# One-element activations of Sigmoid, Ln and SiLU ahead of ScalarE's waits in a two-layer hybrid backbone

## The diff under test

`act_touch` issues an activation on one column of a constant (128 partitions, one element each) into a column of a new tile that nothing reads. It has no wait of its own. In each step from step 0 on it is called before the wait of the forget gate's Sigmoid (steps 0 to 13), with Ln before the first pair of state copies (steps 0 to 15), and with SiLU before the wait of the output gate (eight steps).

```diff
+    K.touch = A.tile("touch", [128, 3 * (LAST + 1)])
...
+def act_touch(K, l, s, n, func):
+
+    if s < 0:
+        return
+    at = 3 * s + n
+    K.act.e.activation(out=K.touch[:, at:at + 1], in_=mp(K, "epsD"), func=func).then_inc(*K.S["touch"].up((l, s, n)))
...
     if f is not None:
+        act_touch(K, l, s, 0, AF.Sigmoid)
         act.wait_ge(S["pf"], (l, f))
         if f >= 2:
             act.wait_ge(S["em"], (l, f - 2))
         act.e.activation(out=K.sg_t[f % 2][:], in_=K.ps[K.bank[("F", l, f)]][:], func=AF.Sigmoid).then_inc(*S["sig"].up((l, f)))
     act_fill(K, l, s, 0)
     if b is not None:
+        act_touch(K, l, s, 1, AF.Ln)
         act_states(K, l, b, 0)
...
     if c is not None and second(c):
+        act_touch(K, l, s, 2, AF.Silu)
         act.wait_ge(S["pg"], (l, c))
```

More of the change, by code:

```diff
@@ L194 @@
            "sq_act", "sq_pool", "sq_dve", "stat", "ln", "rstd", "nt", "h_act", "h_pool",
-           "pf", "sig", "k", "lnf", "scan", "e1", "em", "pq", "qp", "kp32", "kp", "kh", "tr", "khT", "zv", "vtm", "vm",
+           "touch", "pf", "sig", "k", "lnf", "scan", "e1", "em", "pq", "qp", "kp32", "kp", "kh", "tr", "khT", "zv", "vtm", "vm",
            "decx", "dz", "dk", "kv", "st0", "st", "sbf", "skb", "stb", "zero", "s0b", "score", "pt", "out", "oacc", "oadd",
```

## The program it belongs to

```python
def log_forget(z, lb):
    return logaddexp(log(lb), log1p(-lb) + log_sigmoid(z))      # log(lb + (1 - lb) * sigmoid(z))

def hgrn_chunk_scan(q, logf, v, s0):                            # chunks of 32 tokens
    kc = -expm1(lf); bcum = cumsum(lf, axis=3); blast = bcum[..., -1:, :]
    chunk_kv = einsum("bhnsk,bhnsv->bhnkv", kc * exp(blast - bcum), vc)
    # S_n = exp(blast) * S_{n-1} + chunk_kv
    o = o_intra + einsum("bhntk,nbhkv->bhntv", qc * exp(bcum), s_starts)

o = o_fw + flip(o_bw)
o = o * rsqrt(mean(o * o) + EPS) * norm_g * silu(g_out)
```

## Baseline

| | |
|---|---|
| time, median | 2733.22 us |
| profiled execution: its time, its span | 2731.24 us, 2730.2 us |
| busy: TensorE, VectorE, ScalarE, GpSimd | 85%, 50%, 36%, 25% of the span |
| chain that ended last, by engine | PE 61%, DVE 19%, issue 10%, ACT 7% |
| granted TensorE clock, mean of that core | 0.949 |

### Its profile

How to read it: one execution, slowest core, us unless ns; L and a number is a source line. 1 busy time by engine, 2 the same in 40 slices (tenths; PEclk the granted TensorE clock), 3 DMA queues, 4 the chain that set the end, 5 groups by cost and what they waited for, 6 DMA issues and landing times.

```text
span 2730.2 us, 35612 instructions; the slowest of 8 cores (2721.8 to 2730.2 us)
## 1 busy us (share of the span) xinstructions
PE 2331.5 (85%) x11809; PEld 1046.9 (38%) x12024; DVE 1357.1 (50%) x1882; ACT 974.5 (36%) x1399; POOL 690.9 (25%) x761
## 2 busy tenths in 40 slices
PE   2487877688999899999987787677899999999997
PEld 1233333233444344444434333333344444444443
DVE  1568876668333612321366887666743362122225
ACT  2666666422222411011147575843222242101111
POOL 2431111057443400000143111103754440000011
PEclk9789988899999999999989998789999999999998
DMA  9111132122313144112261122212231122222224
GB/s 222 39 19 28 25 52 48 30 45 36 89 32 92 25 70 71 34 33 41 71 141 19 19 34 49 51 24 35 47 93 29 39 65 43 43 35 39 39 36 124
DMA packets 36291, 143.55 MB, mean 53 GB/s; under 512 B 13200, under 2 KB 13968, under 8 KB 27408
## 3 DMA queue, kind: packets, MB, share of 16 engines
q0 software_dynamic: 18544, 95.79, 21.0%
q1 hardware_dynamic: 17568, 45.47, 5.3%
HBM read 218.15 MB, written 18.87 MB: 87 GB/s over the span
## 4 chain that ended last, share of the span: by engine, by line
PE 61%; DVE 19%; issue 10%; ACT 7%; DMA 1%; DVEq 1%; POOL 1%; ACTq 0%; another core or an unknown queue 0%; POOLq 0%
PE ps L715 40%; PE ps L1087 11%; DVE acc L1462 5%; PE ps L1045 4%; PE ps L1027 2%; DVE wk L1660 1%; DMA wp<-wt 1%; ACT Sbd L1131 1%; PE ps L612 1%; DVE ntmp L694 1%; DVE PT L1576 1%; DVEq L54 1%; PE ps L794 1%; DVE vm L1400 1%; DVE wk L1668 1%
## 5 line engine op out<-in xcount | busy, mean ns | idle before, releaser
L715 PE MATMUL ps<-h,wp 128*128 128x512 bf16 x6122 | 1460.4, 390 | 203.0 <-POOL h L635 36.3
L715 PEld LDWEIGHTS ps<-h,wp 128*128 128x128 bf16 x6272 | 611.1, 100 | 987.7 <-issue 327.9
L1810 DVE TENSOR_TENSOR act<-ps,sil 128x512 bf16<-128x512 f32 x176 | 121.4, 692 | 482.2 <-PE ps L715 472.9
L1371 ACT ACTIVATE sil<-ps 128x512 f32<-128x512 f32 x176 | 104.6, 597 | 642.3 <-PE ps L715 642.3
L1359 ACT ACTIVATE sg<-ps 128x512 f32<-128x512 f32 x256 | 152.9, 597 | 447.8 <-PE ps L715 315.3
L1087 PE MATMUL ps<-act,wp 128*128 128x512 bf16 x1381 | 304.1, 379 | 5.5 <-DVE act L1810 4.1
L543 POOL DMA_DIRECT2D wp<-wt x120 | 66.4, 554 | 806.3 <-PE ps L715 609.9
L1748 DVE SCALAR_TENSOR_TENSOR x<-ps,mod,x 128x512 f32<-128x512 f32 x192 | 144.1, 751 | 241.8 <-PE ps L1087 191.8
L1087 PEld LDWEIGHTS ps<-act,wp 128*128 128x128 bf16 x1408 | 137.5, 98 | 171.1 <-issue 5.9
L1462 DVE SCALAR_TENSOR_TENSOR acc<-upad,cpk_sb,acc 128x512 f32<-128x512 f32 x240 | 181.6, 757 | 22.6 <-DVE acc L1462 0.9
L1728 POOL TENSOR_TENSOR mt<-mt,pr 128x512 f32<-128x512 f32 x96 | 137.9, 1437 | 172.0 <-DVE pr L1703 171.1
(11 more groups left out here) (164 smaller groups left out, 2311.1 us busy)
## 6 DMA issues: line engine op xcount, KB each, us to landing
wp<-wt POOLq DMA_DIRECT2D x52, 1024.0 KB, 10.3
wp<-wt POOLq DMA_DIRECT2D x48, 512.0 KB, 6.3
x<-xT SPq DMA_DIRECT2D x8, 2048.0 KB, 16.9
wp<-wt POOLq DMA_DIRECT2D x16, 704.0 KB, 7.4
xs<-x SPq DMA_DIRECT2D x4, 2048.0 KB, 7.3
x<-xs SPq DMA_DIRECT2D x4, 2048.0 KB, 13.8
yT<-yb SPq DMA_DIRECT2D x32, 256.0 KB, 3.2
wp<-wt POOLq DMA_DIRECT2D x4, 768.0 KB, 11.1
```

Source lines behind the costliest of these rows:

```text
L715: i = K.pe.e.matmul(K.ps[bank][:], lhsT=wt[:, off + kc * step:off + kc * step + 128], rhs=K.h[:, kc, GS[g]], start=(kc == 0), stop=(kc == ...
L1371: act.e.activation(out=K.sil[u % 2][:], in_=K.ps[2 * (u % 2)][:], func=AF.Silu).then_inc(*S["fsil"].up((l, hf, jj, g)))
L1810: dve.e.tensor_tensor(out=K.ffa[:, jj, GS[g]], in0=K.ps[2 * (u % 2) + 1][:], in1=K.sil[u % 2][:], op=ALU.mult).then_inc(*S["fact"].up((l, ...
```

## On the chip

New time over old: 0.9961, so close to no change.

| | before | after |
|---|---|---|
| time, median | 2732.93 us | 2721.77 us |
| ratio after/before, 95% interval | | 0.9961 (0.9950 to 0.9972) |
| span of the profiled execution, slowest core | 2730.2 us | 2720.8 us |
| mean span of the eight cores (from the list of cores) | 2726.6 us | 2718.5 us |
| table loads on ScalarE, one core | 113 | 113 |

What follows compares the result with a forecast made beforehand. No engine was taken as saturated in the recurrent stage; waits run mostly through VectorE's queue. Hidden loads of 56 us less touch cost leave up to 48 us, about a quarter counting: 11 off 2733, so 2722 us, range 2706 to 2736.

Steps and rivals of the forecast that it cites:

- The mechanism: Recurrent stage: nothing is removed; table loads of 1283 ns start after the waits, and a touch free of waits draws them ahead.
- The sum: 56 us of ScalarE hidden, less part of the touches, up to 48 us ahead; 11 us off 2733 reaches the end.
- The quarter: Whole kernel: about a quarter of ScalarE's 48 us counted as time, 11 us.
- the split: Hidden load time on ScalarE: Sigmoid 18 us (20 waits), SiLU 15 us (12 waits), Ln 23 us (18 x 1.28).
- The cost of touches: On ScalarE, 76 touches at about 0.2 us: 15 us, half of it inside the same waits.
- The worst case that the prediction named: Waits that matter are over when ScalarE reaches the touch; loads only delay state copies, all 76 touches add: 2748 us.

## Afterwards

### Why the prediction was right in its sum and wrong in its parts

**The main cause.** The kernel is 11 us faster because in four places of each layer a table load no longer stands between an engine that has delivered and another that has nothing else to do: the Sigmoid in step 12 and the SiLU in steps 8, 14 and 16. With only these 8 of the 76 touches the time fell to 0.9961 of before, just as with all of them; with the other 68 alone it was 0.9996, no measurable gain. With touches that draw no load (Copy in place of the three functions) it was 1.0004. Read as waits, in layer 0, the SiLU of step 8 gives 1.28 us (TensorE waits 0.94 in place of 2.22), that of step 16 gives 1.27 (VectorE 6.59 in place of 7.86), that of step 14 gives 0.39 (TensorE's wait is gone), and the Sigmoid of step 12 gives 1.1 to 1.3 (VectorE 1.79 or 1.59 in place of 2.86). That is about 4 us a layer and about 8 in two, the size by which the mean span of the cores fell (8.1 us). TensorE's granted clock in the matmuls of steps 12 and 14 adds to this or takes from it, by about 1 us in a step.

**The mechanism held.** The prediction said that no load goes away, that the loads stand behind the waits, and that a touch draws them ahead. The traces show 113 loads before and after, each 1283 ns, 66 of them now at the touches, and ScalarE's wait ahead of the SiLU down from 42.1 to 25.6 us. The Trainium skill, page "ScalarE: Activation LUTs", section "What ACT_TABLE_LOAD costs", gives about 1283 ns for a load, which agrees, and about 1380 ns of drain with each switch, which this trace does not show: in the kernel before, a Square that starts at 348.11 us and takes 0.61 is followed by a load at 348.74, 0.02 us later.

**The sum held, by a share that was not derived.** The prediction took 56 us of hidden loads, less half of the touches' 15 us, and let about a quarter of those 48 us reach the end: 11 us, as measured. The quarter was a guess at an average. That it came out is luck: what happens is not an average. A hidden load is worth between 0.4 and its whole 1.28 us in four places of a layer, and the other 34 touches of a layer together give nothing that can be measured.

**The step that failed is the split.** It gave Ln the largest share, 23 of 56 us hidden, 18 loads of 1.28 us, and set the SiLU aside because its result is wanted late. Measured alone, the touch of Ln gave nothing (1.0001), that of Sigmoid 6.6 us (0.9976), that of SiLU 7.4 us (0.9973). Two things were overlooked:
- The SiLU's result is wanted late, but the bank that it reads is wanted at once. In step 8 TensorE's next matmul waited 2.22 us for that bank, after the change 0.94; and VectorE waited for that matmul. In step 16 the square of the next job stands behind the SiLU on ScalarE, and VectorE waited 7.86 us for what comes of it, after the change 6.59. A reader of ScalarE is not only who takes its result: it is also who takes the buffer that it frees, and who waits for what stands behind it in its queue.
- Ln's load is hidden where ScalarE waits for VectorE's states, and there VectorE is the late engine. There are 14 Lns with such a wait, not 18, and in the kernel before, for all but two of them, VectorE's scan of the result began 2.3 to 7.1 us after the Ln had ended. Making the engine that waits faster cannot help the engine that it waits for. The prediction had the number that says so, 17.0 us of waits for the Ln in all, and used it only to shrink the total.

**The cost of touches** was taken as up to 15 us, half of it hidden. ScalarE's busy time for them is 15.3 us (76 of 201 ns), but with Copy in place of the functions, so that only this cost was left, the kernel was slower by a ratio of 1.0004 (0.9993 to 1.0015), about 1 us. The worst case that the prediction named, all touches on the path and 2748 us, needed them to fall where ScalarE is the late engine, and few do. One that does is the touch of Ln in step 8: with the touches of Ln alone VectorE's wait for that Ln rose from 0.33 to 0.55 us.

**What stays open.** With the touches of Sigmoid alone, the one of step 12 shortens VectorE's wait for the Ln by 1.1 us, from 2.86 to 1.79, but its step by 2.0. The rest is TensorE's granted clock in the matmuls behind it: eight of them took 2.83 us before and 1.89 with this touch. With only the four places touched they took 3.57, and 1.3 us less of wait made the step of layer 0 only 0.2 us shorter. What sets the clock in these matmuls, and so how much of the 11 us would stay at an unchanged clock, is not shown; no run holds the clock. It is also not shown where the gain of the touch of Ln in step 0 of each layer (VectorE's wait for it falls from 1.2 to 0.4 and 0.6 us) is lost again, for with the touches of Ln alone the kernel took 1.0001 of the time before.

### What to carry to other kernels

A table load that waits behind a semaphore can be pulled ahead of it by a one-element activation for 0.2 us; do it where, in the timeline, the releaser, the load, the activation and the idle engine behind it follow one another without a gap, and look for that engine also among those that want the buffer or the next result in the queue. Do not count hidden waits and take a share: look at each place whether the engine behind it is idle, and for how long; there the load is worth no more than the wait behind it (1.28 us for one SiLU here, 0.39 for another). Here 4 of 38 places per layer held the whole gain that could be measured.

### What was not expected of the hardware

The granted clock of TensorE can differ for the same eight matmuls, from 1.89 us (granted clock 1.00 in that stretch, the upper level of 2.4 GHz) to 3.57 us (0.50, the lower, 1.2 GHz), between kernels that differ only by shifts of about 1 us in what came before. In the first TensorE had waited 3.03 us and then done eight matmuls in 3.56 us; in the second it had waited 2.73 us and done those eight in 2.54 (granted clock 0.71). A gain of 1 us on another engine was so doubled (2.0 us of step for 1.1 of wait) or cancelled (0.2 for 1.3). A single step's time is therefore not proof of a cause; it has to be set beside the wait that it should have shortened, and beside other cores and runs.
